# Loading and splitting the first weight block and the hidden state in four pieces, and warming TensorE with 26 fp32r matmuls at the block boundaries

## The diff under test

Block 0 is loaded as four transfers of 256 KB, each with the columns of two k-tiles of both halves (gate and up); ScalarE and VectorE split it quarter by quarter, between the tiles of `h`. The parameters and `h`, now in four pieces of two tiles, are issued from ScalarE's queue, ahead of its first table load. The last piece of block 0 signals the block's usual semaphores, so later counts are unchanged. `keep_warm` runs 26 fp32r matmuls on a buffer that the finished sublayer no longer needs (the first tile of `hid_hi`, `y_hi` or `z_hi`, 272 or 256 columns wide), instead of seven fp32 matmuls of 384 columns on the ones and the constants. The dictionary `WARM` that the diff adds is not used.

```diff
+PIECES = 4
@@
+        h_landed = [sem(f"h_landed{i}") for i in range(PIECES)]
+        piece_landed = [sem(f"piece_landed{i}") for i in range(PIECES - 1)] + [landed[0]]
+        piece_hi, piece_lo = sem("piece_hi"), sem("piece_lo")
@@
+        def piece(tile_, q):
+            cols = KD * P // PIECES
+            return tile_[:, 0:2 * KD * P].rearrange("p (s c) -> p s c", s=2)[:, :, q * cols:(q + 1) * cols]
@@ sync
-                    load(0, 0)
-                    sp.dma_start(par[:, :], params).then_inc(par_loaded, 16)
-                    sp.dma_start(h[:, :, :], h_in).then_inc(h_loaded, 16)
+                    for q in range(PIECES):
+                        sp.dma_start(piece(w_raw[0], q), piece(w[name][0, :, :], q)).then_inc(piece_landed[q], 16)
@@ scalar
+            def first_hi(q):
+                act.wait_ge(piece_landed[q], 16)
+                act.activation(piece(w_hi[0], q), piece(w_raw[0], q), ACT.Copy)\
+                   .then_inc(piece_hi if q < PIECES - 1 else hi_ready, 1)
@@ pre_norm
                     if q == 0:
-                        act.wait_ge(h_loaded, 16)
+                        if k % (KD // PIECES) == 0:
+                            first_hi(k // (KD // PIECES))
+                            act.wait_ge(h_landed[k // (KD // PIECES)], 16)
@@
+            act.dma_start(par[:, :], params).then_inc(par_loaded, 16)
+            for q in range(PIECES):
+                ks = slice(q * KD // PIECES, (q + 1) * KD // PIECES)
+                act.dma_start(h[:, ks, :], h_in[:, ks, :]).then_inc(h_landed[q], 16)
             act.preload_act_table_set(LN_EXP_SET)
-            split_hi(0, 0, WIDTH[0])
@@ vector
+            def first_lo(q):
+                dve.wait_ge(piece_hi if q < PIECES - 1 else hi_ready, q + 1 if q < PIECES - 1 else 1)
+                dve.tensor_tensor(piece(w_lo[0], q), piece(w_raw[0], q), piece(w_hi[0], q).bitcast(F32),
+                                  ALU.subtract).then_inc(piece_lo if q < PIECES - 1 else lo_ready, 1)
@@
-            split_lo(0, 0, WIDTH[0])
             dve.wait_ge(par_loaded, 16)
             for k in range(KD):
+                if k % (KD // PIECES) == 0:
+                    first_lo(k // (KD // PIECES))
                 lo_part(0, k, 0, "ffn1_pre0")
@@ tensor, first_block
-                split_ready(n0, 0)
+                if q > 0:
+                    split_ready(n0, 0)
                 for k in range(KD):
+                    if q == 0 and k % (KD // PIECES) == 0:
+                        if k < KD - KD // PIECES:
+                            pe.wait_ge(piece_lo, k // (KD // PIECES) + 1)
+                        else:
+                            split_ready(n0, 0)
@@
-            def keep_warm(count):
-                pe.wait_ge(consts_loaded, 16)
-                for _ in range(count):
-                    pe.matmul(ps[:, 5, 0:3 * P], ones[:, :], sq3[:, :], start=True, stop=True)
+            def keep_warm(u):
+                warm = y_hi[:, 0, :] if u == 1 else z_hi[:, 0, :] if u == 4 else hid_hi[:, first_col(u):T]
+                for _ in range(26):
+                    pe.matmul(ps[:, 5, 0:warm.shape[-1]], warm[:, 0:P], warm, start=True, stop=True)
@@
-                keep_warm(7)
+                keep_warm(u)
```

More of the change, by code:

```diff
@@ L262, in two_blocks @@
         hi_ready, lo_ready, block_used = sem("hi_ready"), sem("lo_ready"), sem("block_used")
-        h_loaded, par_loaded, consts_loaded = sem("h_loaded"), sem("par_loaded"), sem("consts_loaded")
+        par_loaded, consts_loaded = sem("par_loaded"), sem("consts_loaded")
+        h_landed = [sem(f"h_landed{i}") for i in range(PIECES)]
+        piece_landed = [sem(f"piece_landed{i}") for i in range(PIECES - 1)] + [landed[0]]
+        piece_hi, piece_lo = sem("piece_hi"), sem("piece_lo")
         ones_ready, eps_ready = sem("ones_ready"), sem("eps_ready")
@@ L316, in two_blocks @@
         ENTER = ["gu0", "conv_in", "gu1", "gu2", "qkv", "gu3", "mix_in", "ff1"]
+        WARM = {0: ((512, 18),), 2: ((384, 12), (192, 16)), 3: ((512, 10), (128, 20))}
         STATE_BANK = (6, 7, 5)
```

## What the kernel has to compute

```python
h = concat([meta_tokens, x])                       # 272 x 1024
for i in range(2):                                  # first block, two layers
    f = swiglu(rms_norm(h, ln_ffn1[i, 0]), ffn1_w_gu[i], ffn1_w_down[i])
    h = h + 0.5 * rms_norm(f, ln_ffn1[i, 1])
    hn = rms_norm(h, ln_mix[i, 0])
    m = short_conv_mixer(hn, ...) if i == 0 else diff_attention_mixer(hn, ...)
    h = h + rms_norm(m, ln_mix[i, 1])
    f = swiglu(rms_norm(h, ln_ffn2[i, 0]), ffn2_w_gu[i], ffn2_w_down[i])
    h = h + 0.5 * rms_norm(f, ln_ffn2[i, 1])
h = h[meta:]                                        # 256 x 1024, second block
h = h + concat([gla(rmsnorm(h) @ w_in), dilated_attention(...)]) @ w_out
h = h + square(relu(rmsnorm(h) @ w_ff1)) @ w_ff2
return rmsnorm(h)
```

## Baseline

| | |
|---|---|
| time, median of 3 runs | 1453.66 us (1453.46 to 1454.67) |
| profiled execution's own time | 1454.77 us |
| its span in the trace | 1453.0 us |
| mean granted TensorE clock | 0.992 |
| TensorE (PE) busy | 1402.9 us, 97% |
| VectorE (DVE) busy | 896.7 us, 62% |
| ScalarE (ACT) busy | 653.5 us, 45% |
| DMA | 227.54 MB, mean 157 GB/s |
| chain that ended last | PE 84%, DVE 10%, ACT 4%, issue 2% |

### Its profile

One profiled execution on the slowest core, in us unless ns is written; L12 is line 12 of the kernel. 1 busy time (PEld: TensorE's weight loads), 2 busy tenths in 40 slices (PEclk: granted clock), 3 DMA queues, 4 the chain that ended last, 5 costly groups with the idle time before them and its releaser, 6 DMA issues.

```text
span 1453.0 us, 26632 instructions
## 1 busy us (share of the span) xinstructions
PE 1402.9 (97%) x10924; PEld 1361.8 (94%) x10924; DVE 896.7 (62%) x1329; ACT 653.5 (45%) x925; POOL 12.5 (1%) x26
## 2 busy tenths in 40 slices
PE   6999999999999999999999999999999997999997
PEld 6999999998999999999998988999998986899997
DVE  4666547657666537666457877666546566577543
ACT  5444435345444435444444555544535425444332
POOL 0000000000000000000000000000001100000000
PEclk9999999999999999999999999999999999999999
DMA  6555543343555433555553223455653411355550
GB/s 241 174 173 206 199 173 131 131 135 126 173 174 205 174 142 117 173 173 210 181 183 112 82 84 117 167 181 192 231 184 127 175 59 59 125 194 180 196 175 30
DMA packets 29353, 227.54 MB, mean 157 GB/s; under 512 B 3376, under 2 KB 4672, under 8 KB 5088
## 3 DMA queue, kind: packets, MB, share of 16 engines
q1 hardware_dynamic: 28656, 224.75, 44.0%
q0 software_dynamic: 624, 1.77, 0.3%
HBM read 225.44 MB, written 1.06 MB: 156 GB/s over the span
## 4 chain that ended last, share of the span: by engine, by line
PE 84%; DVE 10%; ACT 4%; issue 2%; DMA 0%; DVEq 0%; ACTq 0%
PE ps L1370 24%; PE ps L1372 24%; PE ps L1371 24%; DVE w_lo L813 4%; PE ps L1384 2%; ACT w_hi L446 2%; PE ps L1436 2%; PE ps L1395 1%; PE ps L1396 1%; PE ps L1400 1%; ACT s_exp L594 1%; DVE small L1009 0%; PE ps L1576 0%; PE ps L1578 0%; PE ps L1577 0%
## 5 line engine op out<-in xcount | busy, mean ns | idle before, releaser
L813 DVE TENSOR_TENSOR w_lo<-w_raw,w_hi 128x2048 fp32r<-128x2048 f32 (+2 forms) x188 | 482.0, 2564 | 232.7 <-ACT w_hi L446 232.7
L1370 PE MATMUL ps<-x_hi,w_hi 128*128 128x272 f32 (+1 forms) x2136 | 616.1, 288 | 5.9 <-DVE w_lo L813 5.7
L1372 PE MATMUL ps<-x_hi,w_lo 128*128 128x272 f32 (+1 forms) x2136 | 612.5, 287 | 0.0
L1371 PE MATMUL ps<-x_lo,w_hi 128*128 128x272 f32 (+1 forms) x2136 | 610.7, 286 | 0.0
L446 ACT ACTIVATE w_hi<-w_raw 128x2048 fp32r<-128x2048 f32 (+2 forms) x188 | 401.1, 2134 | 425.9 <-PE ps L1372 420.1
L1370 PEld LDWEIGHTS ps<-x_hi,w_hi 128*128 128x128 f32 x2136 | 403.8, 189 | 13.4 <-DVE w_lo L813 7.2
L1372 PEld LDWEIGHTS ps<-x_hi,w_lo 128*128 128x128 f32 x2136 | 403.9, 189 | 0.0
L1371 PEld LDWEIGHTS ps<-x_lo,w_hi 128*128 128x128 f32 x2136 | 403.5, 189 | 0.3 <-issue 0.2
L1370 PE MATMUL ps<-hid_hi,w_hi 128*128 128x272 f32 (+1 forms) x960 | 276.1, 288 | 0.2 <-DVE w_lo L813 0.2
L1372 PE MATMUL ps<-hid_hi,w_lo 128*128 128x272 f32 (+1 forms) x960 | 274.8, 286 | 0.0
L1371 PE MATMUL ps<-hid_lo,w_hi 128*128 128x272 f32 (+1 forms) x960 | 273.7, 285 | 0.0
(11 more groups left out here) (264 smaller groups left out, 1229.3 us busy)
## 6 DMA issues: line engine op xcount, KB each, us to landing
w_raw<-w_gu SPq DMA_DIRECT2D x88, 1024.0 KB, 4.9
w_raw<-w_dn SPq DMA_DIRECT2D x32, 1408.0 KB, 6.0
w_raw<-w_ff SPq DMA_DIRECT2D x32, 1024.0 KB, 4.9
w_raw<-w_conv_in SPq DMA_DIRECT2D x8, 1536.0 KB, 6.6
w_raw<-w_qkv SPq DMA_DIRECT2D x8, 1536.0 KB, 6.6
w_raw<-w_mix_in SPq DMA_DIRECT2D x8, 1536.0 KB, 6.5
w_raw<-w_conv_out SPq DMA_DIRECT2D x4, 1024.0 KB, 4.8
w_raw<-w_attn_out SPq DMA_DIRECT2D x4, 1024.0 KB, 5.0
```

What stands on the lines that cost most here:

```text
L813: dve.tensor_tensor(w_lo[j % SPLIT][:, 0:width], w_raw[j][:, 0:width], w_hi[j % SPLIT][:, 0:width].bitcast(F32), ALU.subtract).then_inc(lo ...
L1370: pe.matmul(out_ap, w_hi[slot][:, cols], hi(k), start=first, stop=False)
L1371: pe.matmul(out_ap, w_hi[slot][:, cols], lo(k), start=False, stop=False)
L1372: mm = pe.matmul(out_ap, w_lo[slot][:, cols], hi(k), start=False, stop=last)
```

## Timing with the edit

Change in run time: -0.29%.

| | before | changed |
|---|---|---|
| median, 14 runs each side | 1454.6 us | 1450.07 us |
| lowest to highest | 1452.64 to 1457.69 us | 1448.07 to 1453.2 us |
| ratio | | 0.9971, 95% interval 0.9962 to 0.998 |
| span of the profiled execution | 1453.0 us | 1451.1 us |
| mean granted clock in it | 0.992 | 0.991 |

The change is worth 4.2 us by the ratio, with an interval from 2.9 to 5.5 us. The two profiled executions are only 1.9 us apart by their spans, and the runs of one kernel spread over 5 us. The profiled execution of the changed kernel was one of its long ones: 1452.87 us, 2.8 us above its median. The long executions have a lower mean granted clock: of the fourteen of the changed kernel the two with 0.994 took 1448.07 and 1448.36 us, the two with 0.988 took 1453.19 and 1453.2 us.

The account below looks back on a forecast made before the run. TensorE, busy for 97% of the span, was taken to bound the kernel, leaving gains only where it waits: 1453.7 - 4.2 (start) - 0.8 (boundaries) = 1448.7 us, range 1446.2 to 1451.6 us.

Parts of the forecast that it names:

- 4.2 us from the start: Kernel start: second block, ready at 23.70 us, moves about 4.2 us earlier with the first matmul, all on the path.
- 0.8 us from the boundaries: Six boundaries: the shorter warming saves 0.8 us in sum, 0.37 us where TensorE paces, little where VectorE does.
- First matmul at 5.7 us: Kernel start: with block 0 in quarters, the first matmul comes at about 5.7 us instead of 9.96 us.
- The terms behind 4.2 us: After landing and issues by about 4.2 us: 0.5 us w_hi quarter, 0.5 us x_hi beside 0.6 us w_lo quarter.
- The second block moves as far as the first: Kernel start: TensorE paces the first block, so the second block comes about 4.2 us earlier, like the start.
- the slow stretch behind the second block's wait: After the wait for the second block: 3.3 us at granted clock 0.50, expected to stay.
- Boundaries: 0.37 us at three, little at three: Old warming ends at 225.13 us, x_hi ready at 224.76 us: 0.37 us freed at three boundaries, little at three.
- VectorE pace the boundaries into a two-part block: At the three boundaries without three parts per tile, VectorE paces and little of the saving stays.
- The strongest way to a slower kernel: Idle gap costs the clock at all six boundaries: 9.9 us, about 1458.6 us; slower by over 0.2% had chance 0.05.

## Looking back

### Why the prediction was right, and which of its terms were not

A block is here a block of weights. A boundary is the stretch behind each of the six sublayers that have a warming, from the sum of the output's squares to the first product of the next sublayer's second block. The warming is the run of matmuls whose output nobody reads: seven fp32 ones before (the old warming), 26 fp32r ones in the changed kernel (the new). The pieces are block 0, the parameters and `h` as the changed kernel loads and splits them.

The main cause of the gain is the earlier start: TensorE's first product came at 7.04 instead of 9.96 us. With the pieces at the start and the old warming the kernel took 1449.7 us, ratio 0.9962 (0.9948 to 0.9975); with the new warming alone 1455.67 us, ratio 0.9994 (0.9985 to 1.0003); with both 1450.07 us against 1454.6 us, ratio 0.9971 (0.9962 to 0.998). So the new warming adds nothing that these runs can tell from zero. The prediction said 1448.7 us: 4.2 us from the start, 0.8 us from the boundaries. The total and the order of the two terms held. The steps behind them did not all hold, and that the total came this near is in part luck: it put the start somewhat too high, the boundaries too low, and knew nothing of a loss of about 1 us behind them.

**First matmul at 5.7 us.** It came at 7.04 us. The prediction took it that a quarter of the block lands as soon as ScalarE has issued its transfers and loaded its table, at about 4.2 us. ScalarE was ready at 4.84 us, as its five issues took 2.75 us instead of 2.1 us, and the piece landed at 5.4 us. The terms behind 4.2 us, 0.5 us of w_hi and then 0.6 us of w_lo beside x_hi, add up to 5.3 us and not 5.7 us; measured from the start of w_hi to the first matmul they took 1.53 us. With everything else issued only behind it, the same piece landed 3.1 us after its issue instead of 4.0 to 4.6 us (five traces): what had been issued right behind it held it up. The Trainium skill states in "DMA: Bandwidth & Descriptors", section "Issuing engines are not separate DMA queues", that transfers started by the scalar and sync engines run on the same 16 DMA engines and interleave. The run fits that, 3.1 against 4.6 us, though it doesn't separate the two queues. Splitting the load into quarters moved the first quarter's landing by 0.2 us in this pair of traces (5.4 against 5.6 us); it was the quartered work on ScalarE and VectorE, 0.63 and 0.69 us instead of 1.91 and 2.29 us, that brought the 2.9 us. The parameters and `h` also moved to ScalarE's queue; what that did by itself wasn't measured.

**The second block moves as far as the first.** It moved by 2.37 us in the first pair of traces, where the first matmul moved by 2.92 us. At the start matmuls stand 0.23 us apart instead of 0.126 us. That lasted until 13.5 us in the kernel before (3.5 us from its first matmul) and until 11.8 us in the changed one (4.8 us). So in this pair the changed kernel spent more of its start at the slow rate. That isn't a property of the earlier start: it lasted 5.9 us from the first matmul in another trace with the old start (until 15.8 us), and 3.2 us (until 10.2 us) in the trace with the pieces and the old warming. With twelve fp32 matmuls of 128 columns on constants put ahead of the first product the slow rate vanished, and the second block began at 18.56 instead of 21.33 us, 2.1 us of it from the rate. The kernel then took 1447.69 us, ratio 0.9953 (0.9939 to 0.9967).

**The start's size differs from run to run.** With the same code at the start the second block began at 23.70 us in one execution of the old start and at 24.81 us in another. Over two traces with the old start and four with the start of the changed kernel the first boundary began at 219.07 and 220.21 us against 214.79, 215.92, 216.71 and 216.73 us, in the mean 3.6 us earlier. In the earliest, 214.79 us, the slow stretch behind the second block's wait was missing. The predicted 4.2 us is 0.6 us too much by that, but inside the 3.6 to 7.6 us that the runs of the pieces alone give. One pair of traces can't settle a term of this size. The Trainium skill tells of the same in "TensorE: Matmul & The Clock Gate", section "Part 1: The HAM clock gate (the "warmup" mystery)": one and the same kernel has a different number of slow matmuls at its start from run to run. The traces agree: with the old start the first matmuls ran at the slow rate for 3.5 us in one execution and 5.9 us in the other.

**Boundaries: 0.37 us at three, little at three.** The traces show 0.44, 0.33, 0.31, 0.44, nothing and 0.58 us, 2.1 us in sum, and mainly for another reason than the prediction's. It said that the old warming ends 0.37 us too late and that the shorter one frees this. At the first boundary x_hi was ready 5.69 us in, before and after, and the first product started 0.22 us earlier; the other 0.22 us came behind it. With 33 new matmuls, as long as the old seven, which left TensorE no idle time ahead of the first product at any boundary but the fifth, the boundaries were only 0.01 to 0.06 us longer than with 26 and stayed 0.3 to 0.6 us below the old (except the fifth). What was saved is mainly the hand-over: behind the fp32 warming the second product followed the first by 0.42 us, behind an fp32r one by 0.13 us. Nor does VectorE pace the boundaries into a two-part block (gate and up, without a third part), as was said: before, the tiles came 1.21 us apart there, with TensorE's own six products and the square's two passes and no idle time, and so most of a saving ahead of them stays, 0.33 and 0.31 us of 0.44 us at the second and third boundary. The fifth had nothing to save, as x_hi arrives after either warming has ended.

**What the boundaries gave, the mixers took back in part.** This was not foreseen. From boundary 6's end to the first square of the feed-forward layer behind the mixers the kernel took 136.5 to 136.7 us with the old warming (two traces) and 137.6 to 138.2 us with the new (five). The work is the same, and the traces run alike until a slow stretch of 6.8 us at 1.2 GHz, which falls over another head of the dilated attention: 109 us behind the start of boundary 6 before, 116 us in the changed kernel. What moves it isn't shown. So the net of the warming is 0.4 to 1.2 us by the traces, near the predicted 0.8 us by two errors that cancel, and its own ratio of 0.9994 fits.

**The strongest way to a slower kernel.** The prediction named a lost clock at all six boundaries, for 1458.6 us. With 26 fp32r matmuls TensorE idles 0.6 us (1.7 us at the fifth), and the clock stayed at 2.4 GHz there. Without any warming TensorE idled 3.7 to 4.8 us, the clock fell at all six, and the kernel took 1460.48 us, ratio 1.0038 (1.0025 to 1.0051). The mechanism was right, and its condition was not met.

### What to carry to other kernels

A split of the first load pays through the engines behind it, which can start on a part; the part itself landed only 0.2 to 0.8 us before the whole block used to, as its companions were in flight. TensorE's first matmuls ran at half rate here (0.23 us apart instead of 0.126 us), so that the waiting time ahead of them was worth filling. A matmul that only keeps TensorE busy is better of the kind that follows it: 0.29 us at each switch, which the time of the whole kernel didn't show. Where the clock falls once in a while in stages that wait much, a change elsewhere moves the place of the fall and gives or takes 1 to 2 us, so terms of that size are told by the stage's own rows in several traces and not by one span.

### What the runs showed that was not expected

- From the first fp32r matmul behind an fp32 one to the next it took TensorE 0.33 us (behind the squares of 272 columns) to 0.42 us (behind the old warming of 384 columns), where fp32r ones follow each other in 0.126 us (272 columns, at 2.4 GHz).
- Traces whose code is the same over a stage differ by whether the granted clock falls in it, and the fourteen executions of the changed kernel have mean granted clocks from 0.988 to 0.994. A stretch of 3.4 us near 310 us is in the traces of the kernel before, of the changed one and of the pieces alone, and not in that of the new warming alone; the time from boundary 1 to 2 is then 109.93 us instead of 111.46 us. One near 865 us, in the attention heads, is in the changed kernel's trace and not in the one of the kernel before: 1.6 us.
- Twelve fp32 matmuls of 128 columns on constants, ahead of the first product, brought 2.4 us by the medians (1450.07 us, and 1447.69 us in a separate comparison; the intervals of the two ratios just overlap), and 2.1 us of slow rate in the trace.
